# One fused two-layer backbone kernel: five scheduling edits (decay strips, router logits, channel tables, context part, next block's rows)

## The chip, the cores and the metric

The kernel runs on one core of one Trainium2 chip. The metric is the device time of one execution in microseconds (us), taken as the median of several executions. The engines are named as in the profile: PE is the TensorE product, PEld its weight load, DVE is VectorE, ACT is ScalarE, POOL is GpSimd, SP is SyncE; a "q" behind a name is that engine's instruction queue.

## The reference

Two layers over 512 latent tokens and 256 context tokens of width 1024, all fp32. Layer 0 mixes tokens by a bidirectional retention with 4 heads, layer 1 by a grouped 2-D Fourier transform. After each mixer comes a mixture of 16 experts, of which each token takes two of one group.

```python
for i in range(2):
    mx = split(silu(c) @ w_mod[i] + b_mod[i], 6)            # shift, scale, gate, shift, scale, gate
    hx = rmsnorm(x, norm_mix[i]) * (1 + mx[1]) + mx[0]
    yx = retention(hx, hc, ...) @ w_out  if i == 0  else  real(fft2(hx)) @ fn_w_out
    x  = x + mx[2] * yx
    fx = rmsnorm(x, norm_ffn[i]) * (1 + mx[4]) + mx[3]      # tokens for the experts
    scores = sigmoid(fx @ router_w)                         # 16 scores per token
    x  = x + mx[5] * moe(fx, scores, w_gate[i], w_up[i], w_down[i])
return rmsnorm(x, norm_final)
# retention: att = (q k^T) * decay(distance), o = att v, group norm, * silu(g)
```

The context enters only through the keys and values of layer 0, since layer 1 needs no context and no context output is wanted.

## The kernel before

Every fp32 product is done as three products of a high and a low part: ACT copies an operand to the rounded type (`hi`), DVE subtracts that from the original (`lo`), and the function `three` multiplies high by high, high by low and low by high. So each weight chunk costs one DMA, one ACT pass, one DVE pass and then PE. The stages run one after another, each in a block with a barrier at its end. Within a block every engine has its own list of instructions, written out by hand, and goes through it strictly in order; semaphores hand results over.

1. `phase_first`: the modulation rows of the mixer (PE, from `w_mod`), the normalized tokens, transposed to `xT` (8 slices of 128 columns by 768 tokens, 512 latent and 256 context). Per slice `k` ACT writes `hTh` (two activations), and DVE's `low_part(k)` computes the same in fp32 into `hf` (L326 the latent 512, L328 the context 256) and subtracts (L332). GpSimd also prepares the decay vectors of the 4 heads and writes them to `decays_scr`.
2. `phase_heads`: a loop over 4 heads. Per head 12 weight chunks of `ret_w_in` ("w") give q, k, v, g; 20 quarters of `w_mod` ("m", five vectors of four quarters) are summed by DVE alone (`weigh_mod`, L758). Both share one ring of four buffers `head_raw`, filled by SP in the order of `ITEMS`; SP loads an item when the one four places ahead has been consumed. GpSimd stores each finished vector to `mod_scr` (`store_mod`), rotates q and k (L700, L701), and once per head copies the head's decay vector to 128 shifted rows in memory (`strips_scr`, L702). Behind the item ("w", 9) SP waits for that copy and loads the two strips and `gn` (L502 to L504). DVE multiplies the scores by the strips in `att(j)` (L803). Chunks 12 to 15 are the first four of the next head. The ring's order within a head is m0, w4, m1, w5 to w7, m2, w8, m3, w9, m4, w10 to w15, where each m stands for four quarters of a vector. DVE subtracts the low part of v from the PSUM banks (L829), which PE then overwrites with g.
3. `project_residual` (once per layer): in layer 0 PE first transposes the gated rows (L931), and ACT and DVE split them; in layer 1 the operand is there already (`fh`, `fl`). Weights go through a ring of four. The last four chunks are done token tile by token tile; DVE adds the gated product to the residual `res` (`residual(t)`, L1043, L1046), ACT squares (L998), GpSimd takes the root, DVE makes `tok` (L1052, L1054), PE transposes `tok` (L954), ACT copies the two halves to `fT`, PE multiplies by the router's weights (L962, tokens on the output's partitions), and ACT takes the sigmoid (L1017) behind a table load.
4. `phase_moe` (once per layer): routing, then a loop over blocks of 128 routed rows (16 of them here). Each block has 24 chunks of weights. The rows of the next block lie in `xb`; PE transposes one half after chunk `UP_MID` (L1174) and the other in the first down chunk. ACT loads `xb` for the block after next at the end of its body (L1311); GpSimd loads it once ahead of the loop (L1339).
5. `phase_mix`: gathers layer 0's results, forms the scaled channel tables `gh`, `gl` (8 ACT passes L1657, 8 DVE passes L1716), then the sequence transform per token tile, then the channel transform.
6. `phase_combine`: gather, add, last norm.

```python
                    if k >= RING:
                        act.wait_ge(used, k - RING + 1)
                    act.activation(wh[:, k % RING], raw[:, k % RING], ACT.Copy).then_inc(hi, 1)
```

This is the ACT split of stage 3 (L990 to L992); the changed kernel puts new work ahead of it on the same queue.

## Time and profile before

| | |
|---|---|
| time, median of 3 runs | 2045.55 us (2044.57 to 2047.74) |
| time of the profiled execution | 2048.69 us |
| its span, first to last instruction | 2047.1 us |
| mean granted TensorE clock | 0.954 of full speed |
| PE busy | 1889.6 us, 92% of the span |
| DVE busy | 1529.7 us, 75% |
| ACT busy | 1073.1 us, 52% |
| POOL busy | 186.3 us, 9% |
| HBM traffic | 294 GB/s over the span |

Busy time is the time in which an engine has at least one instruction in work. The stages lie about so in the span: `phase_first` to 61.5 us, heads 62.5 to 560, first projection 563 to 692, experts 693 to 1287, mixing 1288 to 1350, second projection 1351 to 1421, experts to 2017, combine to the end.

### The profile page before, as it was taken

The numbers are of one execution on the slowest core, as the hardware profiler recorded it, in microseconds if no ns is written. First come the engines' busy times: TensorE is split into PE (matmuls) and PEld (weight loads), VectorE is DVE, ScalarE is ACT, GpSimd is POOL, SyncE is SP. The second block draws the span as 40 slices with busy tenths as digits, with TensorE's granted clock in tenths as the row PEclk, the third lists the DMA queues.
The fourth block names the chain that finished last, engine by engine and source line by source line (L and its number), as shares of the span: only waits on it lengthen the run. The fifth ranks groups of instructions, "written<-read, shape, count | busy, mean of one in ns | idle before, by whom it ended". The sixth has DMA issues, their size and how long they took to land. (4 is left out here: it accounts for less than half of the span.)

```text
span 2047.1 us, 26417 instructions
## 1 busy us (share of the span) xinstructions
PE 1889.6 (92%) x8523; PEld 1526.3 (75%) x8523; DVE 1529.7 (75%) x1518; ACT 1073.1 (52%) x995; POOL 186.3 (9%) x229
## 2 busy tenths in 40 slices
PE   7799999999789799999999999687899999999993
PEld 2578677786668578888888888576688888888882
DVE  4765747567343588989898988545798989898985
ACT  4222132222331277777777776433577777777772
POOL 5102122112200200000000000200200000000002
PEclk9899999999989699999999999787999999999997
DMA  7565756566362499999999997422999999999994
GB/s 271 175 224 175 253 144 213 174 215 223 103 257 76 178 407 387 393 391 400 396 389 401 376 405 285 165 84 82 394 391 391 394 393 396 388 393 397 387 391 154
DMA packets 138462, 599.22 MB, mean 293 GB/s; under 512 B 15715, under 2 KB 27923, under 8 KB 88252
## 3 DMA queue, kind: packets, MB, share of 16 engines
q1 hardware_dynamic: 114234, 516.88, 65.2%
q0 software_dynamic: 11216, 38.93, 5.8%
q10 hardware_dynamic: 12980, 43.02, 5.3%
q8 instruction: 17, 0.28, 0.1%
q14 instruction: 15, 0.12, 0.0%
HBM read 548.89 MB, written 53.54 MB: 294 GB/s over the span
## 5 line engine op out<-in xcount | busy, mean ns | idle before, releaser
L1353 DVE TENSOR_TENSOR moe_wl<-raw,moe_wh 128x2048 fp32r<-128x2048 f32 x388 | 874.3, 2288 | 79.6 <-ACT moe_wh L1267 74.4
L1267 ACT ACTIVATE moe_wh<-raw 128x2048 fp32r<-128x2048 f32 x388 | 720.1, 1911 | 144.5 <-PE moe_pg L377 101.5
L375 PE MATMUL heads_pj<-heads_wh,hTh 128*128 128x512 f32 (+1 forms) x512 | 199.4, 389 | 25.3 <-DVE heads_wl L729 12.7
L375 PE MATMUL moe_pg<-moe_wh,moe_xh 128*128 128x512 f32 x528 | 209.2, 396 | 3.3 <-DVE moe_xl L1359 1.7
L377 PE MATMUL moe_pg<-moe_wh,moe_xl 128*128 128x512 f32 x528 | 206.3, 391 | 0.0
L376 PE MATMUL moe_pg<-moe_wl,moe_xh 128*128 128x512 f32 x528 | 205.4, 389 | 0.0
L375 PE MATMUL moe_pu<-moe_wh,moe_xh 128*128 128x512 f32 x512 | 203.3, 397 | 0.0
L375 PE MATMUL moe_pd<-moe_wh,moe_hh 128*128 128x512 f32 x512 | 202.6, 396 | 0.0
L377 PE MATMUL moe_pu<-moe_wh,moe_xl 128*128 128x512 f32 x512 | 200.5, 392 | 0.0
L377 PE MATMUL moe_pd<-moe_wh,moe_hl 128*128 128x512 f32 x512 | 200.1, 391 | 0.0
L376 PE MATMUL moe_pu<-moe_wl,moe_xh 128*128 128x512 f32 x512 | 199.6, 390 | 0.0
L376 PE MATMUL moe_pd<-moe_wl,moe_hh 128*128 128x512 f32 x512 | 199.1, 389 | 0.0
L376 PE MATMUL heads_pj<-heads_wl,hTh 128*128 128x512 f32 (+1 forms) x512 | 195.4, 382 | 0.0
L377 PE MATMUL heads_pj<-heads_wh,hTl 128*128 128x512 f32 (+1 forms) x512 | 195.0, 381 | 0.0
L612 ACT ACTIVATE heads_wh<-head_raw 128x1024 fp32r<-128x1024 f32 x52 | 55.0, 1064 | 199.3 <-DMA head_raw<-in_ret_w_in_dram 199.3
L375 PEld LDWEIGHTS heads_pj<-heads_wh,hTh 128*128 128x128 f32 x512 | 97.9, 191 | 61.8 <-issue 21.4
L758 DVE SCALAR_TENSOR_TENSOR heads_macc<-head_raw,cT,heads_macc 128x512 f32<-128x512 f32 x140 | 106.7, 762 | 34.5 <-DMA head_raw<-in_w_mod_dram 30.2
L375 PEld LDWEIGHTS moe_pg<-moe_wh,moe_xh 128*128 128x128 f32 x528 | 99.5, 188 | 23.8 <-DVE moe_wl L1353 2.4
L377 PEld LDWEIGHTS moe_pg<-moe_wh,moe_xl 128*128 128x128 f32 x528 | 99.1, 188 | 21.4
L376 PEld LDWEIGHTS moe_pg<-moe_wl,moe_xh 128*128 128x128 f32 x528 | 99.3, 188 | 19.7
L377 PEld LDWEIGHTS moe_pu<-moe_wh,moe_xl 128*128 128x128 f32 x512 | 96.4, 188 | 20.8
L377 PEld LDWEIGHTS heads_pj<-heads_wh,hTl 128*128 128x128 f32 x512 | 97.9, 191 | 18.7
(306 smaller groups left out, 2780.5 us busy)
## 6 DMA issues: line engine op xcount, KB each, us to landing
raw<-in_moe_w_gate_dram SPq DMA_DIRECT2D x132, 1024.0 KB, 7.8
raw<-in_moe_w_up_dram SPq DMA_DIRECT2D x128, 1024.0 KB, 7.9
raw<-in_moe_w_down_dram SPq DMA_DIRECT2D x128, 1024.0 KB, 9.1
head_raw<-in_w_mod_dram SPq DMA_DIRECT2D x80, 512.0 KB, 6.4
ys_scr<-tok ACTq DMA_DIRECT2D x34, 512.0 KB, 8.2
head_raw<-in_ret_w_in_dram SPq DMA_DIRECT2D x32, 512.0 KB, 5.1
tok<-xs_scr ACTq DMA_DIRECT2D x32, 512.0 KB, 9.0
xs_scr<-heads_zero POOLq DMA_DIRECT2D x25, 512.0 KB, 7.4
```

The costliest lines, as they stand in the source:

```text
L375: pe.matmul(out, lhs[0], rhs[0], start=start, stop=False)
L376: pe.matmul(out, lhs[0], rhs[1], start=False, stop=False)
L377: return pe.matmul(out, lhs[1], rhs[0], start=False, stop=stop)
L612: act.activation(wh[:, cc], raw[:, slot], ACT.Copy).then_inc(hi, 1)
L758: ins = dve.scalar_tensor_tensor(macc[:, v % 2], raw[:, slot, k % 2], cT[:, k:k + 1], mbias[:] if k == 0 else macc[:, v % 2], ALU.mult, AL ...
L1267: act.activation(wh[:, c % RING:c % RING + 2], raw[:, c % RAW:c % RAW + 2], ACT.Copy).then_inc(hi, 1)
L1353: dve.tensor_tensor(wl[:, c % RING:c % RING + 2], raw[:, c % RAW:c % RAW + 2], f(wh[:, c % RING:c % RING + 2]), ALU.subtract).then_inc(lo, 1)
```

## The change

Five edits in one:

- **Context part.** GpSimd computes the context columns of `hf` (L328 moves from DVE to GpSimd), and the ACT table load that stood first in the heads stage is the last ACT instruction of the first stage.
- **Decay strips.** In each head the copy to `strips_scr` stands behind all five `store_mod` instead of behind the first, and SP waits for it and loads the strips behind ("w", 13) instead of ("w", 9).
- **Logits.** The logits are taken from the transposed residual: `logit = rs * (res @ (router_w * (1 + scale) * norm)) + shift @ router_w`. The weights `rs_w` and the constant `cb` are made at the start of the stage. The product has the 16 experts on the output's partitions and is transposed back. The transposed halves are copied one by ACT and one by DVE; `tok` is made beside it. Order of PE, ACT and DVE at the end of the stage is new.
- **Channel tables.** Of the 8 passes for `gh` and `gl` five stay ahead of the tiles, three go between the tiles (ACT) and behind them (DVE).
- **Next block's rows.** In the expert stage ACT loads `xb` for the next block in the middle of the block (`UP_MID`) instead of for the block after next at its end; GpSimd's load ahead of the loop goes away.

```diff
                     act.activation(hTh[:, k, 0:SEQ], xT[:, k, 0:SEQ], ACT.Identity, scale=scale[:, k, 0:1], bias=shift[:, k, 0:1])
                     act.activation(hTh[:, k, SEQ:], xT[:, k, SEQ:], ACT.Identity, scale=scale[:, k, 1:2], bias=shift[:, k, 1:2]
                                    ).then_inc(hi, 1)
+                act.preload_act_table(ACT.Silu)
...
+                pool.wait_ge(copied_a, NTOK)
+                pool.wait_ge(copied_d, NTOK)
+                for k in range(KT):
+                    pool.wait_ge(columns, 4 if k >= 4 else 2)
+                    if k >= 2:
+                        pool.wait_ge(lo, k - 1)
+                    pool.tensor_scalar(hf[:, k % 2, SEQ:], xT[:, k, SEQ:], scale[:, k, 1:2], shift[:, k, 1:2],
+                                       ALU.mult, ALU.add).then_inc(hf_ctx, 1)
...
                         dve.wait_ge(lo, k - 1)
                     own.inc(dve.tensor_scalar(hf[:, k % 2, 0:SEQ], xT[:, k, 0:SEQ], scale[:, k, 0:1], shift[:, k, 0:1],
                                               ALU.mult, ALU.add))
-                    own.inc(dve.tensor_scalar(hf[:, k % 2, SEQ:], xT[:, k, SEQ:], scale[:, k, 1:2], shift[:, k, 1:2],
-                                              ALU.mult, ALU.add))
                     own.after(dve)
+                    dve.wait_ge(hf_ctx, k + 1)
                     dve.wait_ge(hi, k + 1)
                     dve.tensor_tensor(hTl[:, k], hf[:, k % 2], f(hTh[:, k]), ALU.subtract).then_inc(lo, 1)
...
-                        if it == ("w", 9, 0):
+                        if it == ("w", 13, 0):
 
                             sp.wait_ge(g_ready, h * NX + 1)
                             sp.wait_ge(a_lo, h * NTOK + 1)
@@ -613,7 +621,6 @@
...
-                act.preload_act_table(ACT.Silu)
...
+                    for v in range(1, MH):
+                        store_mod(v)
                     pool.dma_start(scr["strips"][bass.ds(h, 1)].rearrange("o (p q) -> (o p) q", q=VEC + 1)[:, 0:VEC],
                                    scr["decays"][bass.ds(h, 1)].to_broadcast([P, VEC])).then_inc(strips_made, 16)
-                    for v in range(1, MH):
-                        store_mod(v)
...
         with nc.Block() as block:
 
             @block.sync
             def _(sp):
+                for v in range(2):
+                    sp.dma_start(mrow[v * KT:(v + 1) * KT, :], scr["mod"][layer, 0:1, (3 + v) * D:(4 + v) * D]
+                                 .rearrange("o (k p) -> (o k) p", p=P)).then_inc(mrow_in, 16)
+                sp.dma_start(mrow[2 * KT:, :], a["norm_ffn"][layer:layer + 1, :].rearrange("o (k p) -> (o k) p", p=P)
+                             ).then_inc(mrow_in, 16)
+                sp.dma_start(rw[:], a["router_w"].rearrange("(k p) e -> p k e", p=P)).then_inc(rw_in, 16)
                 if rows is not None:
                     for t in range(NX):
                         sp.dma_start(rows[:, t], scr["gated"][t * P:(t + 1) * P, :]).then_inc(rows_in[t], 16)
...
-                sp.dma_start(rw[:], a["router_w"].rearrange("(k p) e -> p k e", p=P)).then_inc(rw_in, 16)
...
+                pe.wait_ge(mrow_in, 48)
+                pe.transpose(acc[7][:, 0:3 * KT], mrow[:], ident[0:3 * KT, 0:3 * KT]).then_inc(mrow_T, 1)
+                pe.wait_ge(rw_in, 16)
+                pe.wait_ge(mcol_ok, 1)
+                for k in range(KT):
+                    last = pe.matmul(acc[6][:, 0:NE], mcol[:, 0, k].to_broadcast([P, P]), rw[:, k], start=k == 0, stop=k == KT - 1)
+                last.then_inc(const_T, 1)
+                pe.wait_ge(cb_ok, 1)
                 for n in range(groups):
...
-                    pe.wait_ge(tok_ok, t + 1)
+                    pe.wait_ge(res_ok, t + 1)
                     for half in range(2):
                         for k in range(4):
                             last = pe.transpose(acc[2 * t + half][:, k * P:(k + 1) * P],
-                                                tok[:, t, (4 * half + k) * P:(4 * half + k + 1) * P], ident[:])
+                                                res[:, t, (4 * half + k) * P:(4 * half + k + 1) * P], ident[:])
                         last.then_inc(tok_t, 1)
...
                 def logits(t):
 
-                    pe.wait_ge(fT_ok, 2 * t + 2)
+                    pe.wait_ge(rsw_ok, 1)
+                    pe.wait_ge(fT_ok, t + 1)
+                    pe.wait_ge(fT_lo, t + 1)
                     for k in range(KT):
-                        last = pe.matmul(acc[2 * t][:, 0:NE], fT[:, t % 2, k], rw[:, k], start=k == 0, stop=k == KT - 1)
+                        last = pe.matmul(acc[2 * t][0:NE, 0:P], rs_w[:, k], fT[:, t % 2, k], start=k == 0, stop=k == KT - 1)
                     last.then_inc(logit, 1)
+
+                def logits_back(t):
+                    pe.wait_ge(lt_ok, t + 1)
+                    pe.transpose(acc[2 * t + 1][:, 0:NE], lt[:, t % 2], ident[0:NE, 0:NE]).then_inc(logit_T, 1)
...
-                    if t == NX - 2:
+                    if t == 1:
                         transpose_tok(0)
-                pe.wait_ge(rw_in, 16)
-                for t in range(1, NX):
-                    transpose_tok(t)
-                    logits(t - 1)
-                logits(NX - 1)
+                    if t == 2:
+                        logits(0)
+                        transpose_tok(1)
+                logits(1)
+                logits_back(0)
+                transpose_tok(2)
+                transpose_tok(3)
+                logits(2)
+                logits_back(1)
+                logits(3)
+                logits_back(2)
+                logits_back(3)
...
+                act.preload_act_table(ACT.Sigmoid)
+                act.wait_ge(mrow_T, 1)
+                act.activation(mcol[:].rearrange("p v k o -> p (v k o)"), acc[7][:, 0:3 * KT], ACT.Copy).then_inc(mcol_ok, 1)
+                act.wait_ge(const_T, 1)
+                act.activation(cb[:], acc[6][:, 0:NE], ACT.Copy).then_inc(cb_ok, 1)
                 for n in range(groups):
...
                 def tok_T(t):
-                    for half in range(2):
-                        act.wait_ge(tok_t, 2 * t + half + 1)
-                        if t >= 2:
-                            act.wait_ge(logit, t - 1)
-                        act.activation(fT[:, t % 2, 4 * half:4 * half + 4].rearrange("p k c -> p (k c)"),
-                                       acc[2 * t + half][:, :], ACT.Copy).then_inc(fT_ok, 1)
-
-                for t in range(NX - 1):
-                    squares(t)
+                    act.wait_ge(tok_t, 2 * t + 1)
+                    if t >= 2:
+                        act.wait_ge(logit, t - 1)
+                    act.activation(fT[:, t % 2, 0:4].rearrange("p k c -> p (k c)"), acc[2 * t][:, :], ACT.Copy).then_inc(fT_ok, 1)
+
+                def logit_row(t):
+                    act.wait_ge(logit, t + 1)
+                    if t >= 2:
+                        act.wait_ge(logit_T, t - 1)
+                    act.activation(lt[:, t % 2], acc[2 * t][0:NE, 0:P], ACT.Copy).then_inc(lt_ok, 1)
+
+                def score(t):
+                    act.wait_ge(lg_ok, t + 1)
+                    act.activation(sc[:, t], lg[:, t], ACT.Sigmoid)
+
+                squares(0)
                 tok_T(0)
-                squares(NX - 1)
-                for t in range(1, NX):
-                    tok_T(t)
-                act.preload_act_table(ACT.Sigmoid)
-                for t in range(NX):
-                    act.wait_ge(logit, t + 1)
-                    act.activation(sc[:, t], acc[2 * t][:, 0:NE], ACT.Sigmoid)
+                squares(1)
+                squares(2)
+                logit_row(0)
+                tok_T(1)
+                logit_row(1)
+                tok_T(2)
+                squares(3)
+                tok_T(3)
+                score(0)
+                logit_row(2)
+                score(1)
+                logit_row(3)
+                score(2)
+                score(3)
 
...
+                dve.wait_ge(mcol_ok, 1)
+                own.inc(dve.scalar_tensor_tensor(mcol[:, 1], mcol[:, 1], 1.0, mcol[:, 2], ALU.add, ALU.mult))
+                own.after(dve)
+                dve.wait_ge(rw_in, 16)
+                dve.tensor_tensor(rs_w[:], rw[:], mcol[:, 1].to_broadcast([P, KT, NE]), ALU.mult).then_inc(rsw_ok, 1)
...
-                def norm(t):
+                def mean(t):
                     dve.wait_ge(sq, t + 1)
                     dve.tensor_scalar(ss[:, t:t + 1], ss[:, t:t + 1], 1.0 / D, EPS, ALU.mult, ALU.add).then_inc(ms, 1)
+
+                def scaled(t):
                     dve.wait_ge(rs_ok, t + 1)
-                    own.inc(dve.scalar_tensor_tensor(tok[:, t], res[:, t], rs[:, t:t + 1], md[:, 1], ALU.mult, ALU.mult))
-                    own.after(dve)
-                    dve.tensor_tensor(tok[:, t], tok[:, t], md[:, 0], ALU.add).then_inc(tok_ok, 1)
+                    dve.scalar_tensor_tensor(tok[:, t], res[:, t], rs[:, t:t + 1], md[:, 1], ALU.mult, ALU.mult
+                                             ).then_inc(tok_scaled, 1)
...
+                def shifted(t):
+                    dve.wait_ge(tok_scaled, t + 1)
+                    own.inc(dve.tensor_tensor(tok[:, t], tok[:, t], md[:, 0], ALU.add))
+
+                def norm(t):
+                    scaled(t)
+                    shifted(t)
+
+                def tok_T(t):
+                    dve.wait_ge(tok_t, 2 * t + 2)
+                    if t >= 2:
+                        dve.wait_ge(logit, t - 1)
+                    dve.tensor_copy(fT[:, t % 2, 4:8].rearrange("p k c -> p (k c)"), acc[2 * t + 1][:, :]).then_inc(fT_lo, 1)
+
+                def logit_sum(t):
+                    dve.wait_ge(rs_ok, t + 1)
+                    dve.wait_ge(cb_ok, 1)
+                    dve.wait_ge(logit_T, t + 1)
+                    dve.scalar_tensor_tensor(lg[:, t], acc[2 * t + 1][:, 0:NE], rs[:, t:t + 1], cb[:], ALU.mult, ALU.add
+                                             ).then_inc(lg_ok, 1)
 
                 residual(0)
-                for t in range(1, NX):
-                    residual(t)
-                    norm(t - 1)
-                norm(NX - 1)
+                mean(0)
+                residual(1)
+                tok_T(0)
+                norm(0)
+                mean(1)
+                residual(2)
+                tok_T(1)
+                norm(1)
+                mean(2)
+                scaled(2)
+                residual(3)
+                tok_T(2)
+                mean(3)
+                tok_T(3)
+                logit_sum(0)
+                shifted(2)
+                logit_sum(1)
+                scaled(3)
+                logit_sum(2)
+                logit_sum(3)
+                shifted(3)
...
                         if i == UP_MID:
-                            pe.wait_ge(x_first, 16)
                             pe.wait_ge(x_in, b * 16 + 16)
                             transpose_x(0)
...
-                act.nop().then_inc(x_in, 16)
...
                         split_hi(b, place(i - 1))
+                        if i == UP_MID:
+                            act.wait_ge(sent, 16 * 2 * NX)
+                            act.dma_start(xb, xs[bass.ds(b + 1, 1)].rearrange("o p d -> (o p) d")).then_inc(x_in, 16)
                         if i == GATE_END + 6:
...
-                            act.wait_ge(sent, 16 * 2 * NX)
...
-                    act.dma_start(xb, xs[bass.ds(b + 2, 1)].rearrange("o p d -> (o p) d")).then_inc(x_in, 16)
...
-                pool.wait_ge(x_t, 2)
-                pool.dma_start(xb, xs[1]).then_inc(x_first, 16)
...
+    EARLY = KT - NX + 1
...
-                for n in range(KT):
+
+                def table_hi(n):
                     act.activation(gh[:, n], gr[:, :, n % 2], ACT.Copy, scale=scol[:, n:n + 1]).then_inc(g_hi, 1)
-                act.wait_ge(v_done, 1)
-                act.activation(vec[:], pU[KT - 1][:, 0:KT], ACT.Copy, scale=float(SEQ) ** 0.5).then_inc(v_ok, 1)
+
+                for n in range(EARLY):
+                    table_hi(n)
...
+                        act.wait_ge(v_done, 1)
+                        act.activation(vec[:], pU[KT - 1][:, 0:KT], ACT.Copy, scale=float(SEQ) ** 0.5).then_inc(v_ok, 1)
+                    if t >= 1:
+                        table_hi(EARLY + t - 1)
...
-                for n in range(KT):
+
+                def table_lo(n):
                     dve.wait_ge(g_hi, n + 1)
                     dve.scalar_tensor_tensor(gl[:, n], gr[:, :, n % 2], scol[:, n:n + 1], f(gh[:, n]), ALU.mult, ALU.subtract
                                              ).then_inc(g_lo, 1)
+
+                for n in range(EARLY):
+                    table_lo(n)
...
+                for n in range(EARLY, KT):
+                    table_lo(n)
```

## Rows read from the trace of the kernel before

**Rows 1.** Windows: projection end, expert stage; PE PEld DVE ACT POOL, clock, DMA, GB/s

```profile
672.00:693.00 21.00, 16.45 (x90) 16.14 (x88) 7.67 (x10) 6.55 (x14) 1.18 (x3) 0.65 0.00 0
...
719.00:1283.00 564.00, 561.77 (x2584) 467.40 (x2584) 510.02 (x329) 402.69 (x288) 0.61 (x1) 1.00 0.95 382
```

**Rows 2.** Waits of the whole span: engine, line, releaser; us in total, times, longest

```profile
PE heads_pj L375 <- DVE heads_vl L829: 9.1, 4, 2.6
...
DVE heads_macc L758 <- DMA head_raw<-in_w_mod_dram: 43.8, 25, 3.7
```

**Rows 3.** Timeline of the second head: start us, us, engine, line; idle before, releaser

```profile
217.30 0.72 POOL L701 TENSOR_TENSOR heads_qk<-heads_rt 128x256 f32<-128x256 f32 x1
...
223.76 0.55 POOL L702 DMA_DIRECT2D strips_scr<-decays_scr  x1
...
230.79 1.54 DVE L758 SCALAR_TENSOR_TENSOR heads_macc<-head_raw,cT,heads_macc 128x512 f32<-128x512 f32 x2 [3.28 <-DMA head_raw<-in_w_mod_dram]
...
246.79 0.75 DVE L758 SCALAR_TENSOR_TENSOR heads_macc<-head_raw,cT,heads_mbias 128x512 f32<-128x512 f32 x1 [3.06 <-DMA head_raw<-in_w_mod_dram]
...
284.63 0.69 DVE L803 SCALAR_TENSOR_TENSOR heads_af<-heads_pS,heads_strip 128x512 f32<-128x512 f32 x1 [4.28 <-PE heads_pS L377]
```

**Rows 4.** DMA view, whole span: issues, KB each, median us from issue to landing

```profile
tok<-xs_scr ACTq DMA_DIRECT2D x32, 512.0 KB, 9.0
...
strips_scr<-decays_scr POOLq DMA_DIRECT2D x4, 895.0 KB, 7.2
...
out_rw<-in_router_w_dram SPq DMA_DIRECT2D x2, 64.0 KB, 8.7
...
ident<-in_identity_dram SPq DMA_DIRECT2D x1, 64.0 KB, 2.3
```

**Rows 5.** Groups by line and form: busy us, mean ns

```profile
L328 DVE TENSOR_SCALAR first_hf<-first_xT,first_scale,first_shift 128x256 f32<-128x256 f32 x8 | 3.2, 405 | 0.0
```

**Rows 6.** Timeline, first stage and the start of the second

```profile
26.91 0.74 DVE L316 TENSOR_SCALAR first_xt<-first_xt,first_rs 128x1024 f32<-128x1024 f32 x1
...
32.60 2.34 POOL L264 TENSOR_TENSOR first_vec<-first_ex 4x1023 f32<-4x1023 f32 x1
...
34.01 1.49 DVE L316 TENSOR_SCALAR first_xt<-first_xt,first_rs 128x1024 f32<-128x1024 f32 x1
...
62.52 1.28 ACT L616 ACT_TABLE_LOAD   x1 [3.80 <-PEq L74]
```

**Rows 7.** Timeline, first projection stage, start and end

```profile
563.21 2.00 SPq L893 DMA_DIRECT2D rows<-gated_scr  x4
...
568.09 9.49 PE L931 MATMUL out_acc<-ident,rows 128*128 128x128 f32 x64 [15.98 <-DMA rows<-gated_scr]
...
672.44 1.29 DVE L1043 TENSOR_TENSOR out_raw<-out_acc,out_gate 128x512 f32<-128x512 f32 x2 [0.95 <-PE out_acc L377]
...
673.11 1.86 PE L962 MATMUL out_acc<-out_rw,out_fT 128*128 128x16 f32 x16
...
673.76 1.23 DVE L1046 TENSOR_TENSOR res<-res,out_raw 128x1024 f32<-128x1024 f32 x1
...
679.93 3.44 PE L962 MATMUL out_acc<-out_rw,out_fT 128*128 128x16 f32 x16
...
691.83 0.18 ACT L1017 ACTIVATE scores<-out_acc 128x16 f32<-128x16 f32 x1 [3.23 <-PE out_acc L962]
```

**Rows 8.** Timeline, second projection stage, start

```profile
1351.03 3.90 ACT L992 ACTIVATE out_wh<-y 128x1024 fp32r<-128x1024 f32 x4 [1.70 <-PEq L74]
...
1353.40 0.79 PE L375 MATMUL out_acc<-out_wh,fh 128*128 128x512 f32 x1 [9.13 <-DVE out_wl L1030]
```

**Rows 9.** Timeline, one expert block in steady state

```profile
892.46 9.13 ACT L1267 ACTIVATE moe_wh<-raw 128x2048 fp32r<-128x2048 f32 x5 [0.75 <-PE moe_pd L377]
...
911.37 0.63 PE L1174 MATMUL moe_pT<-ident,tok 128*128 128x128 f32 x4
```

**Rows 10.** Timeline, mixing stage, ScalarE

```profile
1292.93 5.01 ACT L1657 ACTIVATE mix_gh<-mix_gr,mix_scol 128x512 fp32r<-128x512 f32 x8 [0.30 <-DVE mix_scol L1711]
```

More of the change, by code:

```diff
@@ L874, in project_residual @@
         gate = sb("gate", [P, D])
-        md, nm, junk = sb("md", [P, 2, D]), sb("nm", [P, D]), sb("junk", [P, D])
+        md, nm = sb("md", [P, 2, D]), sb("nm", [P, D])
+        junk = nm
+        mrow, mcol = sb("mrow", [3 * KT, P]), sb("mcol", [P, 3, KT, 1])
+        rs_w, cb, lt, lg = sb("rs_w", [P, KT, NE]), sb("cb", [P, NE]), sb("lt", [NE, 2, P]), sb("lg", [P, NX, NE])
         ss, rs = sb("ss", [P, NX]), sb("rs", [P, NX])
```

10 lines of the change are left out of this document (6 added, 4 removed).

## The prediction, made before the change was timed

> **What bounds the kernel now.** I read the windows view first, stage by stage. In the expert stage of layer 0 PE is busy 561.77 of 564.00 us at full clock [rows 1]; the second expert stage is the same loop. There only a late operand can cost time, and nothing can be gained. What can move lies between: the first stage, the heads, the starts and ends of the two projections, the mixing. The end of the projection is the opposite of the expert stage: PE is busy 16.45 of 21.00 us at a mean clock of 0.65, between its two levels of 1.2 and 2.4 GHz, with nothing on DMA [rows 1]. That is a serial chain from engine to engine.
>
> The waits, read next, tell who is late in the heads. PE waits 9.1 us in four stretches, 2.6 at most, for DVE's low part of v (L829), whose bank it must overwrite with g; and DVE's largest wait for memory is on the `w_mod` quarters of L758, 43.8 us in 25 stretches [rows 2]. So PE waits for DVE, and DVE for the ring. The timeline of the second head shows two quarters later than the rest: 3.28 us at 230.79, right behind GpSimd's copy of the strips (issued 223.76), and 3.06 us at 246.79, right behind the loads of the strips and `gn`, which stand behind ("w", 9) [rows 3]. The copy moves 895 KB and takes 7.2 us [rows 4].
>
> All sums are against the profiled execution's own 2048.69 us, its span of 2047.1 and 1.6 around it. The median of the runs is 3.1 lower, which I take off at the end.
>
> **First stage: −0.2 us** (−4.1 to +1.5). DVE bounds this stage's last part. It loses eight passes of 405 ns, 3.2 us [rows 5]. GpSimd's price for such a pass isn't in the trace; the nearest is its 128x256 subtraction at 0.72 us [rows 3]. Eight of these are 5.8 us, which would fit beside DVE's slices, if both engines ran freely. They did not in the one place where they met: DVE's L316 takes 0.74 us alone and 1.49 at 34.01, while GpSimd's L264 ran from 32.60 to 34.94 [rows 6]. The second ended, by these rows, only after GpSimd's pass. If each waits for the other, a slice loses 0.405 and gets 0.72 less what ACT's slice hides; I take 8 x (0.72 − 0.405) = +2.5, less about 1.4 for slices in which DVE waits for ACT's `hTh` anyway: +1.1. Without that it is −2.8 (the 3.2 less a handover at the end). The Trainium skill, page "SBUF — State Buffer", section "SBUF: two separate sides", says that DVE and GpSimd share a pair of ports as an exclusive lock, held for a whole instruction, when a DVE operation has two SBUF inputs or runs in its two-port mode; this trace agrees (1.49 against 0.74), and the subtraction of L332 is such an operation. By the rule this term is a loss, without it a gain.
>
> The table load of 1.28 us [rows 6] stood first in the heads stage, where ACT's first activations feed everyone; now ACT does it while DVE ends the first stage: −1.3. Its cover is DVE's last slices. Together −0.2.
>
> **Heads: −9.1 us** (−10.5 to 0). GpSimd now copies the strips behind `store_mod(4)`, after m4; SP waits for it behind ("w", 13). During the mod quarters nothing but the ring is on the queues, so the two late quarters come like the others, which wait about 1 us: some (3.28 + 3.06) − 2 = 4.3 us a head on DVE. PE needs DVE at most 2.6 us earlier at L829, so the 9.1 goes. What the new wait holds up: SP's w14 and w15 and the next head's first quarters. The last m4 quarter is done at about 254 in the second head, its store and the copy's 7.2 us (to about 264 by the rows, 271 if slow) lead to strips well before 284.63, where DVE needs them after waiting 4.28 us for PE [rows 3]. If that cover failed by x us, each head would cost x. w12 and w13 go before the wait; of w14 and w15 ACT has need only after three or four chunks of the previous ones. I take this hidden. The 0 end is the case that DVE's late quarters are due to the ring's own bandwidth.
>
> **First projection, start: +4.7 us** (+2 to +8.5). PE, ACT and DVE stand behind new work. SP issues three small row loads and the router's weights ahead of `rows` (four issues, some 2 us), then PE transposes the modulation rows, waits for the router's weights, and does 16-column products for `cb`; only then L931 starts, at 568.09 before, 4.9 us behind the stage's start at 563.2. The load of 64 KB took 8.7 us behind bulk, and the identity's 64 KB took 2.3 [rows 4]; I take 5. The cold price of such products is the last group of the stage, 16 passes of 128x16 in 3.44 us, 1.86 hot [rows 7]; the changed one has eight on a broadcast operand, and I take the 3.44, as the router load's passes are fp32 on a PE that has idled for 16 us. Four issues 2 + landing 5 + products 3.44 + ACT's copy 0.2 to 0.35 = 10.4 behind the start, against 4.9: +5.5; PE starts the transposes already warm, which I estimate to give back 0.8 of their 9.49. The Trainium skill, page "DMA: Bandwidth & Descriptors", section "Specifications", has pieces of under 512 bytes below line rate; the router's rows are 64 bytes, the identity's 512. By that the 2.3 is out of reach and the upper bound nearer; by the identity's row the term would be +2. No row of before separates the piece size from the queue.
>
> **Second projection, start: +10.3 us** (+7.6 to +14.3). Here there is no transposing to hide anything. ACT's split of the first chunk started at 1351.03, with the stage, and PE's first product came 2.37 us later [rows 8]. ACT's list now begins with the copy of `mcol` and of `cb`, in front of L992. So wh waits for three small issues and the router's (1.5), landing 5, products 3.44, copy 0.35 = 10.3. The weights are there already (prefetched in `y`), so that all of it is on the path. This is the dearest edit.
>
> **Ends of both projections: −7.1 each, −14.2 us** (−9 to −16). Before: DVE's add starts at 672.44 after the last product; 1.29 for it, 1.23 for the residual, then square, root, two passes for `tok`, eight transposes, two ACT copies, the cold logits 3.44, a sigmoid that ends at 692.01 [rows 7]: 19.6 us behind the last product. After: 1.29 + 1.23 = 2.5 to the residual; four transposes and half a copy 2.1 (transposes directly from `res`, halves copied by ACT and DVE side by side); logits 1.86 if PE keeps the high clock; copy, transpose back, sum with `rs` and `cb` 1.0; sigmoid and `shifted(3)` 1.2, and about 1.2 for handovers: 9.9. The square, root and `tok` passes lie beside. From this 2.6 must be taken back, for logits(0) (1.86) and a tile's transposes now stand on PE's list ahead of the last tile's products. 19.6 − 9.9 − 2.6 = 7.1. If the clock is low again, each logits product costs 1.6 more (3.44 − 1.86), hence the −9 for both.
>
> **Mixing: −1.1 us** (−1.9 to 0). Eight ACT passes for `gh` take 5.01 us, 0.63 each [rows 10]; three leave the place ahead of the first tile, 1.9. The gathered rows may then be late; I take 1.1. The three go between tiles, on an ACT that waits for PE there.
>
> **Expert stages: 0** (0 to far up). The load of the next block's 512 KB took 9.0 us on ACT's queue [rows 4]. It was issued a block ahead; now it is issued in the middle of the block, behind ACT's split of the fourth of five chunks in the group that starts at 892.46, at about 898.0, and PE takes the first half at 911.37 [rows 9]: 13.3 us against 9.0. Nothing of DVE or ACT hangs on it otherwise. That covers it with 4.3 us to spare; GpSimd's load ahead of the loop is replaced by ACT's in the first block, which waits for the same `sent`.
>
> Sum: −0.2 − 9.1 + 4.7 + 10.3 − 14.2 − 1.1 = **−9.6 us**, 2039.1, less 3.1: **2036**, rounded down to 2035, since PE's shorter waits for scores in the heads, not priced above, go the same way.
>
> **Rivals.** (a) The heads' gain doesn't arrive: DVE's late quarters are the ring's bandwidth (the DMA view's w_mod waits of 43.8 us are spread over 25 stretches [rows 2], which speaks for it; that the two longest lie behind the strips' traffic speaks against). Then 2045, no change. (b) The constants' router load takes 9 us in both stages, as its row says [rows 4]; then both starts cost 4 us more: 2043. For it: the row; against: that row stood behind bulk. (c) GpSimd doesn't hold up DVE: 2031 to 2032. Against it stands the 1.49 [rows 6]. (d) The other side: the load of `xb` is late. It decides from a landing of 13.3 us; each us beyond is one us of PE in each of 32 blocks, for nothing there has slack [rows 1]. At 14.3 us the time is 2067. For it: the share of DMA is 0.95 in this stage [rows 1], so landings queue; against: the median of 9.0 is from the same stage.
>
> **How the numbers follow.** Main case .56, on its own 2029 to 2040 (ends of single terms, which seldom add up); (a) .12, (b) .08, (c) .12, (d) .07, several small mishaps .05. From below (c) to above (b) is 2026 to 2044; left out are (d), the small mishaps and two thirds of (a), 0.20. Within 0.2% (4.1 us, about what a measurement of this kernel can tell from no change) is 2041.5 to 2049.6. Faster: main case, (c), and a part of (b), .76; same: (a) and most of (b), less of (a)'s lower end, .13; slower: (d) and the rest's share with large starts, .11.
>
> **What would show it.** In the changed profile: DVE's waits for L758 near 1 us throughout and L829's wait gone from PE; L332 longer than alone while GpSimd is busy; the first `rows` transpose about 10 us behind the start of stage 3, and in the second projection `out_wh` ten us behind; the first sigmoid following the last product by about 10 us rather than 19.6, with logits at 1.86; in the expert stage no PE wait for `xb`. The prediction is wrong if PE waits at L1174, if DVE waits for the strips at L803, if ACT waits at w14 or the next head's quarters, or if the constants take much less or more than ten us.

## The result and the profile after

The changed kernel takes 2022.6 us (median of 4 runs, 2020.9 to 2028.4) against 2046.6 (4 runs, 2044.6 to 2049.8): ratio 0.9884, interval 0.9863 to 0.9904, 24 us faster. A second set of 6 runs beside the experiments gave 2021.8 and 0.9878 (0.9859 to 0.9897), 25 us faster, where 23 to 25 had been expected. The forecast was 2035, with a range from 2026 to 2044; the direction was right, the size less than half of what came, and the time lies below the range.

The profiled executions differ by 27.9 us in span (2047.1 and 2019.2). I cut both at the first instruction that SP issues in each stage, and at the first product of the heads:

| stretch | before | after | difference | forecast |
|---|---|---|---|---|
| up to the first product of the heads | 66.26 | 63.48 | −2.8 | −0.2 |
| heads | 496.95 | 480.71 | −16.2 | −9.1 |
| first projection | 129.64 | 124.15 | −5.5 | −2.4 |
| first experts | 594.92 | 595.53 | +0.6 | 0 |
| mixing | 63.23 | 62.05 | −1.2 | −1.1 |
| second projection | 70.47 | 70.01 | −0.5 | +3.2 |
| second experts | 596.80 | 594.45 | −2.4 | 0 |
| combine | 28.83 | 28.82 | 0 | 0 |

Not all of these differences are the change's. The first expert stage took 593.4 to 597.8 us over the profiles of this study, in no order that follows the edits. The second took 594.1 to 594.8 us in the six profiles of the changed kernel and its variants, and 596.8 to 599.0 in those of the kernel before and of the single edits but one (strips, 594.6). PE is busy 579.6 us there before and 577.3 after, for the same 2624 matmuls. So the 2.4 us may belong to the edits together; no run here shows which, or why. And of the 2.8 us ahead of the heads 0.9 was there already at the first scale columns (43.99 and 43.11), before an edited instruction ran.

**The heads.** The windows view of the whole stage, before (a row that was not shown above) and after; the columns are the stretch, its length, the busy time of PE, PEld, DVE, ACT and POOL, the clock, the DMA share and GB/s:

```profile
66.26:563.21 496.95, 468.22 (x2088) 369.10 (x2088) 305.12 (x495) 122.64 (x194) 105.25 (x140) 0.98 0.60 194
```

```profile
63.48:544.19 480.71, 462.64 (x2088) 365.53 (x2088) 305.18 (x495) 124.08 (x194) 106.37 (x140) 0.99 0.62 201
```

Read it as two sums. PE is idle 496.95 − 468.22 = 28.7 us before and 18.1 after: 10.7 less. The wait of 9.1 us for the low part of v [rows 2] is gone, and with it one of 1.4 us on the column sums that PE forms from DVE's `heads_macc`. But PE is also busy 5.6 us less, for the same 2088 matmuls: the same products ran faster. Behind the third of the four waits before, the windows show why:

```profile
372.00:379.30 7.30, 4.27 (x17) 2.44 (x15) 5.30 (x9) 3.54 (x7) 0.00 (x1) 0.92 0.98 344
379.30:384.60 5.30, 5.28 (x12) 4.13 (x13) 4.76 (x7) 1.39 (x2) 1.21 (x3) 0.50 0.31 99
384.60:391.00 6.40, 6.40 (x33) 5.32 (x32) 2.04 (x5) 2.16 (x5) 0.20 (x2) 0.97 0.26 82
```

PE had waited 2.55 us, and for 5.3 us thereafter it is granted half its clock, 1.2 instead of 2.4 GHz: 12 matmuls in 5.3 us, then 33 in 6.4. The same happens behind the second wait (2.25 us), from 258.66 to 262.08, and not behind the first (1.99) or the fourth (2.30). In the two stretches PE is busy 5.64 and 3.42 us at half clock, which by the full clock would have been half of that: 4.5 us of the 5.6. Another 0.8 is no part of the edit: the stage began with 4.7 us at half clock before and 3.1 after, and this start varies from 2.9 to 6.1 us over all profiles. After the change the waits view, cut to the heads, has no wait of PE for the low part of v; DVE's wait for `w_mod` has halved against [rows 2]:

```profile
PE heads_pj L383 <- DVE heads_al L813: 3.6, 4, 0.9
PE heads_pj L383 <- DVE heads_rt L796: 3.5, 3, 1.4
```

```profile
DVE heads_macc L765 <- DMA head_raw<-in_w_mod_dram: 22.3, 22, 2.3
```

**The end of the first projection**, which answers to [rows 1]: 10.84 us from the last product's end to the next stage, against 20.45 (672.40 to 692.85) before, and PE keeps the full clock.

```profile
657.50:668.34 10.84, 8.21 (x68) 6.60 (x68) 8.19 (x13) 3.79 (x11) 0.55 (x1) 1.00 0.00 0
695.00:1259.00 564.00, 561.86 (x2584) 467.44 (x2584) 508.54 (x329) 402.44 (x288) 0.00 (x0) 1.00 0.94 381
```

The second row is the expert stage, as it was.

**The starts of the projections**, timeline of the first, then of the second (answers to [rows 7, 8]), and the router's row of the DMA view:

```profile
545.23 0.40 SPq L908 DMA_DIRECT2D out_rw<-in_router_w_dram  x1
...
547.55 3.60 PE L946 MATMUL out_acc<-out_rw,out_mcol 128*128 128x16 f32 x16 [0.80 <-DMA out_rw<-in_router_w_dram]
...
551.42 7.08 PE L956 MATMUL out_acc<-ident,rows 128*128 128x128 f32 x48 [0.28 <-ACT out_cb L1023]
```

```profile
1325.93 1.28 ACT L1019 ACT_TABLE_LOAD   x1 [1.67 <-PEq L74]
...
1326.94 0.41 SPq L908 DMA_DIRECT2D out_rw<-in_router_w_dram  x1
...
1329.29 3.60 PE L946 MATMUL out_acc<-out_rw,out_mcol 128*128 128x16 f32 x16 [1.00 <-DMA out_rw<-in_router_w_dram]
...
1332.92 0.18 ACT L1023 ACTIVATE out_cb<-out_acc 128x16 f32<-128x16 f32 x1 [4.41 <-PE out_acc L946]
1333.00 3.89 ACT L1035 ACTIVATE out_wh<-y 128x1024 fp32r<-128x1024 f32 x4
...
1335.45 0.77 PE L383 MATMUL out_acc<-out_wh,fh 128*128 128x512 f32 x1 [2.57 <-DVE out_wl L1092]
```

```profile
out_rw<-in_router_w_dram SPq DMA_DIRECT2D x2, 64.0 KB, 2.3
```

The router's weights are there 2.3 us after their issue (545.23 to 547.55, and 1326.94 to 1329.29), where 5 had been taken. In the second stage the first product stands 9.5 us behind the stage's start instead of 2.4 [rows 8]: +7.1. In the first the first product of the weights went from 18.6 us (563.21 to 581.83) to 20.6 us (544.19 to 564.74) behind the start: +1.9.

**The first stage**, timeline. DVE's subtraction takes 0.96 us alone and 1.20 where GpSimd works beside it:

```profile
55.06 0.71 POOL L275 TENSOR_SCALAR first_hf<-first_xT,first_scale,first_shift 128x256 f32<-128x256 f32 x1 [1.14 <-DVE hTl L340]
55.38 1.20 DVE L340 TENSOR_TENSOR hTl<-first_hf,hTh 128x768 fp32r<-128x768 f32 x1
...
58.76 0.96 DVE L340 TENSOR_TENSOR hTl<-first_hf,hTh 128x768 fp32r<-128x768 f32 x1
```

The subtraction started at 55.38, inside GpSimd's pass of 0.71 us, and lost 0.24 us to it; held up to the pass's end it would have lost 0.39 (55.38 to 55.77). The rows of before have the same shape: there 0.75 was lost (1.49 against 0.74) where 0.93 was left of the pass (34.01 to 34.94) [rows 6]. So the hold is there, to within 0.2 us of the pass's end, but what was left of the pass was short. Four of the eight subtractions take 1.20 us, four 0.96: about 1 us in all.

**Mixing and the next block's rows.** ScalarE's table passes, against [rows 10], the load of the next block's rows with PE's first use, against [rows 9], and PE's waits for these rows over the whole span, before and after:

```profile
1269.02 3.17 ACT L1756 ACTIVATE mix_gh<-mix_gr,mix_scol 128x512 fp32r<-128x512 f32 x5 [0.30 <-DVE mix_scol L1816]
```

```profile
871.46 0.36 ACTq L1395 DMA_DIRECT2D tok<-xs_scr  x1
...
887.45 0.63 PE L1275 MATMUL moe_pT<-ident,tok 128*128 128x128 f32 x4
```

```profile
PE moe_pT L1174 <- DMA tok<-xs_scr: 2.3, 2, 2.0
```

```profile
PE moe_pT L1275 <- DMA tok<-xs_scr: 2.0, 2, 1.2
```

In the changed kernel the wait comes once in each expert stage, in its first block (0.8 us at 713.3 and 1.2 at 1440.2), and in no later block.

### The profile page after: what moved, and what is told of

Read it like the earlier page. It is cut to its first block and busy times, and to the rows that moved or that the text cites. A ratio compares the mean times of both kernels' runs of the same rounds, so it can differ in the third digit from the quotient of the medians.

```text
span 2019.2 us, 26557 instructions
## 1 busy us (share of the span) xinstructions
PE 1875.4 (93%) x8565; PEld 1512.8 (75%) x8565; DVE 1533.0 (76%) x1530; ACT 1071.8 (53%) x999; POOL 192.3 (10%) x235
## 5 line engine op out<-in xcount | busy, mean ns | idle before, releaser
L385 PEld LDWEIGHTS moe_pd<-moe_wh,moe_hl 128*128 128x128 f32 x512 | 96.1, 188 | 20.7
```

The lines of the kernel that those rows point to most:

```text
L385: return pe.matmul(out, lhs[1], rhs[0], start=False, stop=stop)
```

## The experiments

Each kernel is the one before with one edit, unless it says otherwise; times beside the kernel before on the same chip. Its median in the three sets was 2047.0, 2047.0 and 2046.7.

**1. The strips edit alone.**

```diff
-                        if it == ("w", 9, 0):
+                        if it == ("w", 13, 0):
...
+                    for v in range(1, MH):
+                        store_mod(v)
                     pool.dma_start(scr["strips"][bass.ds(h, 1)].rearrange("o (p q) -> (o p) q", q=VEC + 1)[:, 0:VEC],
                                    scr["decays"][bass.ds(h, 1)].to_broadcast([P, VEC])).then_inc(strips_made, 16)
-                    for v in range(1, MH):
-                        store_mod(v)
```

> The kernel before with the strips edit alone (copy behind all five stores, loads behind w13). Theory 1, the waits and the clock behind them: PE's idle time in the heads stage falls by 10.5 us (28.7 to 18.2) and its busy time there by about 5 us, since the granted clock no longer falls to half behind a wait of 2.3 to 2.6 us: time 15 to 16 us shorter. Theory 2, the waits alone, as in the prediction: 9 to 10.5 us shorter and PE's busy time in the stage unchanged. Theory 3, the gain of the heads comes in good part from the other edits (an earlier start, a warmer PE): under 7 us.

2034.1 us, ratio 0.9937 (0.9918 to 0.9957), 13 us faster. In its trace the heads take 481.25 us, 15.7 less; PE is idle 18.3 us (10.5 less) and busy 463.0 (5.2 less):

```profile
65.86:547.11 481.25, 462.98 (x2088) 365.66 (x2088) 304.96 (x495) 124.18 (x194) 105.29 (x140) 0.99 0.62 200
```

Theory 3 is out, and in the trace theory 1 holds: both the idle and the busy time fall with this edit. The times moved by 13, between the sizes of theories 1 and 2, and their interval (9 to 17 us) takes in both, so it is the traces that decide. All thirteen profiles say the same. In the six that have PE's wait for the low part of v and no repeated subtraction, the heads take 494.4 to 500.6 us with PE busy 466.0 to 472.0, and the clock falls to half behind one to three of the four waits, at a price of 2.9 to 8.9 us of busy time. In the six without the wait PE is busy 462.5 to 464.3, and the clock never falls between the stage's start and the end of its work.

**2. Only the loads late**, the copy as before.

```diff
-                        if it == ("w", 9, 0):
+                        if it == ("w", 13, 0):
```

> The kernel before with only the loads of strips and gn moved behind w13; the copy of 895 KB stays behind the first store. Theory 1, each of the two transfers delays the quarters next to it: the wait of 3.06 us for vector 4 falls to about 1, that of 3.28 us for vector 2 stays; PE's wait for the low part of v (9.1 us) falls by half or more, 4 to 8 us shorter in all. Rival, the copy alone is the cause: no change within 2 us. Rival, the loads alone are the cause: the whole gain, 10 to 16 us.

2034.4 us, ratio 0.9934 (0.9915 to 0.9953). The heads take 485.3 us in the trace, 11.6 less. The timeline of the second head answers to [rows 3]; these are DVE's waits for the mod quarters of vectors 2, 3 and 4:

```profile
226.06 1.54 DVE L758 SCALAR_TENSOR_TENSOR heads_macc<-head_raw,cT,heads_macc 128x512 f32<-128x512 f32 x2 [3.42 <-DMA head_raw<-in_w_mod_dram]
...
235.10 1.54 DVE L758 SCALAR_TENSOR_TENSOR heads_macc<-head_raw,cT,heads_macc 128x512 f32<-128x512 f32 x2 [0.85 <-DMA head_raw<-in_w_mod_dram]
...
244.02 1.54 DVE L758 SCALAR_TENSOR_TENSOR heads_macc<-head_raw,cT,heads_macc 128x512 f32<-128x512 f32 x2 [0.69 <-DMA head_raw<-in_w_mod_dram]
```

The wait behind the copy stays (3.42), the one behind the loads is gone. So each transfer held up the quarter next to it, as theory 1 has it. But theory 1 expected 4 to 8 us, and the 12.7 that came lie where the rival "the loads alone" had put them: taking the loads away is enough for PE to wait no more for the low part of v, and the times of 1 and 2 can't be told apart. Moving the copy while the loads stay was not tried. How the loads do it stays open in part. Before, they stood on SP's own list between ("w", 9) and the next quarters:

```profile
237.59 0.35 SPq L502 DMA_DIRECT2D heads_strip<-strips_scr  x1
...
239.24 3.05 SPq L487 DMA_DIRECT2D head_raw<-in_w_mod_dram  x3
```

These quarters went out 2.1 us behind the end of ("w", 9)'s issue (237.13), against 0.9 in this run (231.95 to 232.83), so some 1.2 us of the late quarter are SP's turn, and the rest a slower landing; no run separates the two. The copy still costs something in the trace, 3.1 us of PE's waits in the chain of modulation rows:

```profile
PE heads_pS L522 <- DVE heads_mout L776: 3.1, 3, 1.4
```

**3. The changed kernel without the strips edit**: the lines of experiment 1 stand again as in the kernel before.

> The changed kernel with the strips edit undone. If the strips edit is worth in company what it is worth alone (15.7 us of the heads stage in its trace, 13.0 in the times), 2034 to 2038, with PE idle 28 to 29 us in the heads stage and the clock at half behind some waits. Rival: the other edits had already taken part of it (a shorter first stage, another clock at the start): 2028 or less.

2034.5 us, ratio 0.9938 (0.9925 to 0.9951), against 2021.8 with it: 12.6 us. PE waits 7.5 us for the low part of v again, is idle 27.0 us in the heads and busy 467.5. The edit is worth the same alone and in company, and the time is in the expected range; the idle time came out a little under the 28 to 29 expected.

```profile
PE heads_pj L383 <- DVE heads_vl L836: 7.5, 4, 2.3
```

**4. The wait put back by hand**, in the changed kernel: DVE repeats a subtraction four or eight times ahead of the low part of v, and the result is overwritten.

```diff
+                    dve.wait_ge(v_hi, h * NTOK + 1)
+                    for n in range(4):
+                        dve.tensor_tensor(vl[:, 0], pj[0][:, :], f(vh[:, 0]), ALU.subtract).then_inc(again, 1)
+                        dve.wait_ge(again, h * 4 + n + 1)
```

> The changed kernel with four more subtractions on DVE (0.61 us each with their handover about 0.7, 2.7 us in all) ahead of the low part of v in each head, whose result is overwritten. Theory 1: PE waits at the first product of g again by 2.7 us less the slack, and where the wait passes some 2 us the granted clock falls to half behind it, so that PE's busy time grows too: cost of one head about 1.5 times the wait. Theory 2: PE's busy time in the heads stage stays 462.6 us and only its idle time grows.

> The same with eight subtractions, 5.5 us a head. Theory 1: PE's idle time grows by about 4 x 2.7 us over that with four, and its busy time by more than 5 us (the clock at half behind each of the four waits). Theory 2: busy time unchanged.

Four: 2022.0 us, ratio 0.9876 (0.9850 to 0.9901), the same as the changed kernel's 2021.8. DVE is busy 11.5 us more (316.7 against 305.2), 2.9 a head, and the heads stage takes 481.7 us: DVE has that much slack. Eight: 2037.0 us, ratio 0.9945 (0.9927 to 0.9964), 15 us slower than the changed kernel; its profiled execution was a shorter one than that median, with a span of 2030.4. PE's wait is back and the stage takes 491.8 us, 25.3 idle and 466.5 busy:

```profile
PE heads_pj L383 <- DVE heads_vl L841: 8.7, 4, 2.5
```

The windows behind the wait of the second head, and then PE's timeline at the first:

```profile
253.60:255.10 1.50, 1.43 (x6) 1.21 (x7) 1.50 (x4) 0.00 (x0) 0.00 (x0) 1.00 0.00 0
255.10:258.60 3.50, 3.50 (x11) 2.69 (x10) 3.23 (x5) 0.00 (x0) 0.52 (x1) 0.51 0.00 0
258.60:262.00 3.40, 3.40 (x21) 2.89 (x20) 0.00 (x0) 0.48 (x2) 0.73 (x2) 1.00 0.18 36
```

```profile
133.91 0.50 PE L383 MATMUL heads_pj<-heads_wh,hTh 128*128 128x512 f32 x1 [2.10 <-DVE heads_vl L841]
134.25 0.39 PE L384 MATMUL heads_pj<-heads_wl,hTh 128*128 128x512 f32 x1
```

Against the changed kernel idle time grew by about 7 us and busy time by 2 to 4 (its two profiles have 462.6 and 464.3), so a wait brings the clock down with it, as theory 1 says, but not every time: behind two of the four waits (2.53 and 1.94 us) the clock fell for 3.4 us, behind the others (2.10 and 2.15) it did not. That is 3.4 us of busy time, where more than 5 had been expected; the idle time is 6 us over that with four subtractions, where 4 x 2.7 had been expected. The length of the wait alone does not decide it; what does stays open.

**5. The context part and the table load; the table load alone.** The context part's lines are those of the change; the table load moves from the head of ACT's list in the heads stage to its end in the first stage:

```diff
                     act.activation(hTh[:, k, SEQ:], xT[:, k, SEQ:], ACT.Identity, scale=scale[:, k, 1:2], bias=shift[:, k, 1:2]
                                    ).then_inc(hi, 1)
+                act.preload_act_table(ACT.Silu)
...
-                act.preload_act_table(ACT.Silu)
                 for s in g_out:
```

> The kernel before with the context part by GpSimd and the table load at the end of the first stage. By the trace of the changed kernel the subtraction behind it takes 0.96 to 1.20 us, not twice as long, so that the first product of the heads starts 2 to 3 us earlier: time 2 to 4 us shorter. Rival, the prediction's exclusive hold: no change within 1 us.

> The kernel before with only ACT's table load moved to the end of the first stage. From the second half's scale columns to the first product of the heads 12.6 us before, 11.2 in the changed kernel: if the table load gives all of it, 11.3; if the context part gives a share, 11.3 plus that share. In the time 1.3 us shorter, below what the rounds can tell. Rival: the load is hidden anyway, 12.6.

Context: 2048.7 us, ratio 1.0007 (0.9991 to 1.0022). Table alone: 2048.2, 1.0006 (0.9992 to 1.0019). Neither can be told from no change in the times; of the 2 to 4 us expected of the context kernel its interval leaves at most 1.8. The traces say more, if one measures from the first half's scale columns (the first DVE row of `first_scale` behind 40 us) to the first product of the heads, which hardly varies from run to run: 22.27 us before, 21.26 with the table load alone, 20.36 with both, 20.37 in the changed kernel. The five profiles without either edit have 22.26 to 22.44. So the table load is worth 1.0 and the context part 0.9. On the shorter stretch that had been expected, from the second half's scale columns, it is 12.64 before, 11.63 with the table load alone and 11.18 with both: the table load again gives 1.0, not the whole 1.3.

**6. The logits edit alone**, all of the change in the function of the projection stage.

> The kernel before with the logits edit alone. By the stages of the two traces the first projection stage is 5.5 us and the second 0.5 us shorter, 6 in all. Rival, the prediction's own sizes (constants 4.7 and 10.3 dearer, ends 7.1 cheaper each): 1 us slower to 1 us faster.

2043.0 us, ratio 0.9973 (0.9958 to 0.9988), about 4 to 5 us faster. The expected 6 lies inside the interval (2.5 to 8.6 us), the rival's "1 us slower to 1 us faster" outside. In the trace the first projection is 5.4 us shorter (124.21) and the second 0.5 (69.97), as in the changed kernel.

**7. The channel tables and the next block's rows**, both edits as in the change.

> The kernel before with the channel tables' edit and the next block's rows edit. By the two traces the mixing stage is 1.2 us shorter; the expert stages stay where they scatter (593 to 599 us each in the profiles so far), PE never waits for the next block's rows: 0 to 2 us shorter. Rival, rows late by 1 us per block: 30 us longer.

2042.5 us, ratio 0.9977 (0.9966 to 0.9988), 4 to 5 us faster, more than expected. The mixing stage is 2.7 us shorter in this trace (60.58), 1.2 to 1.6 in the changed kernel's two. PE's only wait for the rows is again the one in the first block of each expert stage (3.5 us in two, 2.3 before). The expert stages do not account for the rest: they sum to 594.89 + 598.40 = 1193.3 us, against 1191.7 before. Where it lies stays open.

The medians of the single edits give 13.0 + 4.1 + 4.2 − 1.7 = 19.6 us, against 25.2 for the changed kernel in its set. The difference of 5.6 us is inside the intervals added up, so these runs don't show whether the edits help one another.

**8. The constants moved to the end of the stage**, a version that the starts of the projections suggest. It is the changed kernel, with the weights and `cb` made among the last chunks, in bank 1 while that is free, and SP's loads and DVE's and ACT's parts moved along (PE's part is shown):

```diff
-                pe.wait_ge(mrow_in, 48)
-                pe.transpose(acc[7][:, 0:3 * KT], mrow[:], ident[0:3 * KT, 0:3 * KT]).then_inc(mrow_T, 1)
-                pe.wait_ge(rw_in, 16)
-                pe.wait_ge(mcol_ok, 1)
-                for k in range(KT):
-                    last = pe.matmul(acc[6][:, 0:NE], mcol[:, 0, k].to_broadcast([P, P]), rw[:, k], start=k == 0, stop=k == KT - 1)
-                last.then_inc(const_T, 1)
-                pe.wait_ge(cb_ok, 1)
...
+                        if t == 1 and k == kt - 2:
+                            mod_columns()
...
                     if t == 2:
                         logits(0)
+                        constant()
                         transpose_tok(1)
```

> The changed kernel with the making of the column weights and of the logit constant moved from the start of the projection stage to its end: the transpose of the modulation rows after the third of the last four chunks of tile 1, the 16-pass product behind the logits of tile 0. By the trace of the changed kernel the second projection's first product then starts 2.4 instead of 9.5 us behind the stage's start, and the product costs 1.9 us at full clock instead of 3.6: about 5 us shorter in the second stage and 0 to 1 in the first. Rival: the hot product and the transpose delay the last tile by what they save: no change. Rival: DVE, whose list at the end is full, gets late by the two operations and the end grows by 1 to 2 us a stage.

2018.2 us (6 runs, 2016.1 to 2021.5), ratio 0.9862 (0.9842 to 0.9883), 3.7 us below the changed kernel's 2021.8 in the same set, where about 5 had been expected. The second projection takes 65.91 us, 4.1 less than 70.01; the first 124.52 (124.15 and 125.21 in the changed kernel). The first product of the second projection, and the constant's product in its new place, at full clock:

```profile
649.29 1.96 PE L974 MATMUL out_acc<-out_rw,out_mcol 128*128 128x16 f32 x16
...
1330.80 0.80 PE L383 MATMUL out_acc<-out_wh,fh 128*128 128x512 f32 x1 [10.39 <-DVE out_wl L1097]
```

The product now follows the stage's start (1327.13) by 3.7 us instead of 9.5. The remaining 1.3 against the kernel before is the table load of the sigmoid, which the edit left first on ACT's list. So 5.9 was won at the start and 1.8 spent on PE at the end. It is the fastest version of the study.

## Why the prediction was wrong, step by step

The path of each edit was found. What was left out is what a wait does to the clock of the products behind it, and two terms of the sum were mis-sized, the heads and the starts of the projections. Either miss alone (7.1 and 6.0 us) would have left the time inside the range; together they passed its end at 2026.

- **Heads, −9.1 forecast, −16.2 in the trace (−15.7 for the edit alone, 12.6 to 13 us in the times).** This is the step that failed. The sum counted PE's waits and no clock. The waits went as forecast: 10.5 us, with the 1.4 that only the lower bound held (the prediction put them at the scores; by the waits view PE waited there for the modulation sums). But the price of a wait is the wait and the products behind it at half clock. That was another 4.5 us in this trace and 2.9 to 8.9 us in the six profiles that have the waits, and the lower bound of −10.5 had no room for it. Most of the remaining 1 us is the colder start of the stage in the profile before, which is scatter. The rival in which the gain does not arrive did not come true: the late quarters were late because of the strips' transfers, as experiment 2 shows for the loads. The covers held: no wait for the strips, and DVE had 2.9 us a head to spare.
- **Starts of the projections, +4.7 and +10.3 forecast, +1.9 and +7.1 measured.** The mis-sized term is the router's landing, 2.3 us in place of 5. The low bound had been the identity's load, of the same 64 KB, and this load took exactly that; the same load had taken 8.7 us from its old place behind the bulk loads. The Trainium skill, page "DMA: Bandwidth & Descriptors", section "Specifications", puts pieces under 512 bytes below line rate. That had made me lean away from the low bound; here the router's 64-byte pieces took no longer to land than the identity's 512-byte ones (2.3 us each). The cold product, 3.60 us for 3.44, was right. The router's load was issued 1.0 us behind the stage's start, where 2 and 1.5 had been taken. In the first stage the working had also slipped: its four terms add up to 10.6 to 10.8, not 10.4. The table load of 1.3 us at the start, which ACT does while the loads are under way, was in no term and cost nothing there.
- **Ends of the projections, −7.1 each forecast, −7.4 and −7.6 measured.** This is from the first product to the next stage: 111.0 to 103.6 us in the first projection, 68.1 to 60.5 in the second. The clock stayed at full, as the forecast had it.
- **First stage, −0.2 forecast, −1.9 measured on that stretch.** The table load gave 1.0 of 1.3. The context part gained 0.9 where a loss of 1.1 had been taken: the hold between GpSimd and DVE is there, but costs 0.24 us in each of the four slices in which they meet, and the sum had charged all of GpSimd's 0.72 in all eight. The Trainium skill, page "SBUF — State Buffer", section "SBUF: two separate sides", has the second of two such instructions blocked until the first is done. These rows agree with it nearly (0.24 lost of 0.39, 0.75 of 0.93); the prediction's step from it, that the term is then a loss, was wrong, as the hold ended with a short pass.
- **Mixing, −1.1 forecast, −1.2.** Right in the changed kernel; in experiment 7 it was −2.7.
- **Next block's rows, 0.** Right: 16.0 us from issue (871.46) to PE's use (887.45), landing after 8.1 by the DMA view's median, and no wait but the one in each stage's first block, 2.0 us in two against 2.3 before. The margin was wider than the 13.3 us I had counted.

Together: 7.1 too little in the heads, 2.8 and 3.2 too dear at the starts, 0.3 and 0.5 too little at the ends, 1.7 in the first stage. These are 15.6 us on top of −9.6, or −25.2. The other 2.7 of the 27.9 are the 0.9 ahead of the edited code and the expert stages' 1.8, whose cause is open. The medians differ by 24.0 to 25.2 us, less than the two profiles, so some of these terms are too large by what these two executions happened to catch.

## What to carry to other kernels

A wait of two microseconds on the matmul engine has two prices: look at the granted clock and at the length of the matmuls behind it, and compare the busy time of equal work, not the idle time alone. To price a small load, take the row of a load of the same size on a quiet queue; a median from behind bulk transfers is the queue's price. A transfer that stands in the way of a tight ring can go where the ring is idle, and it is enough to remove the late item that ends in a wait of the bounding engine, not every late item.

## What the runs showed of the hardware

- The clock fell to half behind waits of 1.94 and 2.53 us and not behind 2.10 and 2.15, with the same work around them. When it fell, PE ran about 3.4 us at 1.2 GHz in these, and 5.3 us behind the wait of 2.55 in the kernel before. Such falls may be a part of why the kernel before scatters more than the changed one here (2039 to 2054 us over all sets, against 2020 to 2028): its fastest runs had a mean granted clock of 0.957, its slowest 0.952 to 0.954.
- A load of 64 KB in pieces of 64 bytes landed in 2.3 us on a queue with only three small loads ahead, as one in pieces of 512 bytes did. From its old place behind the bulk loads it had taken 8.7 us.
- The copy of 895 KB took 7.2 us beside the ring of before and 4.7 us when it was issued behind the last mod quarter; the mod quarters went from 6.4 to 4.8 us to landing, by the medians of the DMA view. With the loads alone moved the quarters took 5.1 us and the copy 7.1. The quarters before, then quarters and copy after:

```profile
head_raw<-in_w_mod_dram SPq DMA_DIRECT2D x80, 512.0 KB, 6.4
```

```profile
head_raw<-in_w_mod_dram SPq DMA_DIRECT2D x80, 512.0 KB, 4.8
...
strips_scr<-decays_scr POOLq DMA_DIRECT2D x4, 895.0 KB, 4.7
```
